# Prompt attention by head pairs on row halves, with the gated unit between the pairs, and the output projection between the samples

### What is the reference?

```python
def band_attention_prompt(q, k, v, rel_bias):        # chunks of 64, each reads itself and 8 before it
    s = einsum('bqhd,bkhd->bhqk', qc, kb) * scale + bias
    s = where(key_pos >= 0, s, NEG_INF)
    return einsum('bhqk,bkhd->bqhd', softmax(s), vb)

def band_attention_sample(q, k, v, cache_k, cache_v, rel_bias):   # 16 new rows on 512 cached + 16 own keys
    kk, vv = concatenate([cache_k, k], 1), concatenate([cache_v, v], 1)
    s = einsum('bqhd,bkhd->bhqk', q, kk) * ATT_HEAD_DIM ** -0.5 + bias
    return einsum('bhqk,bkhd->bqhd', softmax(s), vv)

def parallel_mixer_output(y_ssm, y_att, w_glu, out_norm_ssm, out_norm_att, w_out):
    val, gate = split(gelu(y_ssm) @ w_glu, 2)
    y_s = val * sigmoid(gate)
    cat = concatenate([rms_norm(y_s, out_norm_ssm), rms_norm(y_att, out_norm_att)], -1)
    return cat @ w_out
```

### What does the change do?

1. The gated unit's products leave their block and go between the head pairs: `gg` and `gv` in turn for pairs 0 to 7, `gs` for pairs 8 to 11 (`GLU_FILL`). ScalarE's tanh and VectorE's product move with them.
2. Scores are issued for two heads at once. The two heads stand on the two halves of the contraction rows, in chunks of 256 columns, in turn, and each writes its own bank.
3. A sample's scores use a query block of 32 columns for a head pair. The four pairs write four column quarters of the array and do not accumulate. The query blocks shrink from 4096 to 1024 columns. The first sample's scores come behind the last head pair's.
4. The output products stand between the steps of the samples, two for each sample (`OUT_FILL`). The square sums go by row tile between head pairs; those of the sample rows come last, with an `ss` product of their own.
5. The memory keys are loaded and normalized inside the sample loop. SP loads w11 earlier and the first memory keys and values later, ahead of w12.
6. `keep_running` issues 128-column products of the identity, whose results are overwritten: 18 before the last routing product, 16 before the ranks, 8 before the tables, 20 before the first expert turn and 7 before its gate products.

```diff
+NPU = len(PROMPT_UNITS) // 2
+
+GLU_FILL = {m: [(("gg", "gv")[m % 2], m // 2)] if m < 8 else [("gs", m - 8)] for m in range(12)}
+
+OUT_FILL = [[]] + [[("oS", i), ("oA", i)] for i in range(8)] + [[("oS", 8)], [("oS", 9)]]
...
-    for c in range(4):
-        o += [("gg", c), ("gv", c)]
-
     o += [("S", 0), ("S", 1)]
-    o += [("gs", c) for c in range(4)]
-    n = len(PROMPT_UNITS)
-    for i in range(n + 4):
-        if 2 <= i < n:
-            o.append(("S", i))
-        if 0 <= i - 2 < n:
-            o.append(("PT", i - 2))
-        if i >= 4 and (i - 4) % 2 == 1 and i - 4 < n:
-            o.append(("PV", (i - 4) // 2))
+    for m in range(NPU + 2):
+        if m + 1 < NPU:
+            o += [("S", 2 * m + 2), ("S", 2 * m + 3)]
+        if m + 1 == NPU:
+            o += [("sA", 0), ("sB", 0)]
+        o += GLU_FILL.get(m, [])
+        if m < NPU:
+            o += [("PT", 2 * m), ("PT", 2 * m + 1)]
+        if 0 <= m - 1 < NPU:
+            o.append(("PV", m - 1))
+    o.append(("ss", 0))
     for b in range(NB + 3):
-        if b < NB:
+        if 0 < b < NB:
             o += [("sA", b), ("sB", b)]
+        o += OUT_FILL[b]
         if 0 <= b - 1 < NB:
             o += [("sPa", b - 1), ("sPb", b - 1)]
         if 0 <= b - 2 < NB:
             o.append(("sPV", b - 2))
         if 0 <= b - 3 < NB:
             o.append(("sO", b - 3))
-    for t in range(NT + 1):
-        if t < NT:
-            for c in range(2):
...
+        def keep_running(ps, n):
+
+            for _ in range(n):
+                nc.tensor.matmul(ps[:, 0:P], ident, ident, start=True, stop=True)
+
...
+            def glu_products(products):
+                for kind, c in products:
+                    if (kind, c) == ("gg", 0):
+                        w_at(4)
+                        pe.wait_ge(S["gelu_step"], 4)
+                    if kind == "gs":
+                        ps = claim(pe, ("gs", c))
+                        for j, o in enumerate((512, 0)):
+                            for k in range(4):
+                                last = nc.tensor.matmul(ps[:, j * P:(j + 1) * P], wg[:, k, o + c * P:o + (c + 1) * P],
+                                                        yT[:, k, TP:T], start=(k == 0), stop=(k == 3))
+                        last.then_inc(product_ready, 1)
+                    else:
+                        o = 512 if kind == "gg" else 0
+                        dense((kind, c), lambda k: wg[:, k, o + c * P:o + (c + 1) * P], lambda k: yT[:, k, 0:TP], TP, 4)
 
             pe.wait_ge(drained["qkT"], 10)
...
-            def scores(i):
-                t, h = PROMPT_UNITS[i]
-                ps = claim(pe, ("S", i))
-                lo = HD * (h % 2)
-                nc.tensor.matmul(ps[:, 0:P * (t + 1)], qT[lo:lo + HD, h // 2, tok(t)], kT[lo:lo + HD, h // 2, 0:P * (t + 1)],
-                                 start=True, stop=True).then_inc(product_ready, 1)
+            def scores(m):
+
+                t, h = PROMPT_UNITS[2 * m]
+                two = [claim(pe, ("S", 2 * m + h2)) for h2 in range(2)]
+                n = P * (t + 1)
+                for c0 in range(0, n, 256):
+                    c1 = min(c0 + 256, n)
+                    for h2 in range(2):
+                        lo = HD * h2
+                        ins = nc.tensor.matmul(two[h2][:, c0:c1], qT[lo:lo + HD, h // 2, tok(t)], kT[lo:lo + HD, h // 2, c0:c1],
+                                               start=True, stop=True)
+                        if c1 == n:
+                            ins.then_inc(product_ready, 1)
 
             scores(0)
-            scores(1)
-            for c in range(4):
...
+            def sample_scores(b):
+
+                ps = claim(pe, ("sA", b))
+                pe.wait_ge(S[f"kc{b % 2}"], 16 * (b // 2 + 1))
+                for a in range(NPAIR):
+                    last = nc.tensor.matmul(ps[32 * a:32 * a + 32, :], qblk[:, b, a, :], kc[b % 2][:, a, :], start=True, stop=True)
+                last.then_inc(product_ready, 1)
+                ps = claim(pe, ("sB", b))
+                for a in range(NPAIR):
+                    last = nc.tensor.matmul(ps[32 * a:32 * a + 32, 0:P], qblk[:, b, a, :], kT[:, a, TP:T], start=True, stop=True)
+                last.then_inc(product_ready, 1)
+
+            def out_products(products):
+                for kind, i in products:
+                    wo = w_at(9 + i % 2, i < 2)
+                    k0, src = (0, ysT) if kind == "oS" else (4, yaT)
+                    pe.wait_ge(S["branch_scaled"], 2 * NT if (kind, i // 2) == ("oA", NT - 1) else 2 * NT - 1)
+                    dense((kind, i), lambda k: src[:, k, tok(i // 2)], lambda k: wo[:, k0 + k, :], 512, 4)
+
+            def square_sums(i, columns):
...
+            BRANCH = {6: (1, 0), 8: (0, 0), 9: (0, 1), 10: (1, 1), 11: (0, 2), 12: (0, 3), 13: (0, 4), 14: (1, 2)}
...
+            for m in range(NPU):
+                attn_out(2 * m)
+                attn_in(2 * m + 2)
+                attn_out(2 * m + 1)
+                if m + 1 < NPU:
+                    attn_in(2 * m + 3)
+                glu_rows(GLU_FILL.get(m, []))
+                if m >= 2:
+                    pv_out(m - 2)
+                if m in BRANCH:
+                    branch_sums(*BRANCH[m])
+                    branch_scale(*BRANCH[m])
+            pv_out(NPU - 2)
+            pv_out(NPU - 1)
+            branch_sums(1, 3)
+            branch_scale(1, 3)
...
+            for b in range(1, NB + 1):
+                attn_out(n + b - 1)
+                if b == 1:
+                    done(dve, ("ss", 0))
+                    ps = bank(("ss", 0))
+                    link(v.tensor_scalar(ssg[:, 0:NT], ps[:, 0:NT], 1.0 / 16, None, ALU.mult))
+                    v.tensor_copy(ssg[:, NT:2 * NT - 1], ps[:, NT:2 * NT - 1]).then_inc(drained["ss"], 1)
+                if b >= 2:
+                    dve.wait_ge(S["rstd_g_ready"], 1)
+                    out_rows("oS", b - 2)
+                    out_rows("oA", b - 2)
+                if b < NB:
+                    attn_in(n + b)
+                if b >= 3:
+                    spv_out(b - 3)
+                if b == 4:
+                    mem_key_sums()
+                if b >= 6 and b < 8:
+                    dve.wait_ge(S["mk_factor"], 1)
+                    mem_key_rows(2 * (b - 6))
+                    mem_key_rows(2 * (b - 6) + 1)
+            out_rows("oS", 7)
...
 
+            load_w(11)
+            done(sp, ("oA", 9))
             load_mem_keys(0)
             load_mem_values(0)
-            load_w(11)
             load_w(12)
             load_w(13)
             load_mem_keys(1)
```

More of the change, by code:

```diff
@@ new lines, in _ @@
+            out_rows("oS", 7)
+            out_rows("oA", 7)
+            spv_out(NB - 2)
+            out_rows("oS", 8)
+            spv_out(NB - 1)
+            branch_sums(1, NT - 1)
+            branch_scale(1, NT - 1)
+            out_rows("oS", 9)
+            for i in range(4):
+                turn_out("x1T", i, norm_mem)
+            done(dve, ("ss", 1))
+            v.tensor_copy(ssg[:, 2 * NT - 1:2 * NT], bank(("ss", 1))[:, 2 * NT - 1:2 * NT]).then_inc(drained["ss"], 1)
+            dve.wait_ge(S["rstd_g_ready"], 2)
@@ L2044, in _ @@
+            out_rows("oA", 8)
+            out_rows("oA", 9)
+            for i in range(4, 10):
+                turn_out("x1T", i, norm_mem)
             done(dve, ("oA", 9))
```

320 lines of the change are left out of this document (136 added, 184 removed).

### What did one profiled run look like?

The page is one execution under the profiler, slowest core; times in us unless marked ns, Lnnn a source line. Parts: engine busy times, 40 slices in busy tenths (PEclk is TensorE's granted clock), DMA queues, the critical chain, the costliest instruction groups (busy, mean ns, idle before and its releaser), DMA issues.

```text
span 1099.9 us, 12521 instructions
## 1 busy us (share of the span) xinstructions
PE 965.8 (88%) x4646; PEld 543.5 (49%) x4646; DVE 423.2 (38%) x1067; ACT 201.2 (18%) x450; POOL 165.5 (15%) x197
## 2 busy tenths in 40 slices
PE   6999988997989977899999898999569999978780
PEld 2444464554454445544544584455445655555350
DVE  1723647644344466426433441124462111101114
ACT  2311140214133322200100132101101111111110
POOL 0223100000024422200011231000011111111000
PEclk9999988998975599899999899999769999999895
DMA  9641325245540026720400516740429999999917
GB/s 360 258 56 57 84 89 160 96 144 186 203 153 1 1 77 230 270 112 39 189 2 1 191 65 263 303 192 39 191 70 418 424 424 424 423 424 423 385 55 295
DMA packets 43420, 213.91 MB, mean 194 GB/s; under 512 B 7632, under 2 KB 14296, under 8 KB 30864
## 3 DMA queue, kind: packets, MB, share of 16 engines
q1 hardware_dynamic: 33648, 188.56, 43.9%
q0 software_dynamic: 8992, 21.93, 6.2%
q10 hardware_dynamic: 720, 2.62, 0.6%
HBM read 196.41 MB, written 24.01 MB: 200 GB/s over the span
## 4 chain that ended last, share of the span: by engine, by line
PE 72%; DMA 14%; DVE 7%; SPq 2%; issue 2%; ACT 1%; POOL 1%; POOLq 0%; DVEq 0%; ACTq 0%
PE banks L776 33%; PE banks L517 9%; DMA arena<-in_exp_gu 9%; PE banks L529 4%; PE banks L927 3%; PE banks L806 3%; PE banks L944 2%; SPq L675 2%; DVE arena L1607 2%; DMA arena<-in_ck_t 2%; PE banks L962 1%; DMA arena<-moe_scratch 1%; PE banks L1082 1%; PE banks L972 1%; PE banks L1111 1%
## 5 line engine op out<-in xcount | busy, mean ns | idle before, releaser
L776 PE MATMUL banks<-arena 128*128 128x512 f32 (+1 forms) x976 | 418.5, 584 | 5.1 <-DVE arena L2051 3.0
L776 PEld LDWEIGHTS banks<-arena 128*128 128x128 f32 x976 | 183.1, 192 | 209.2 <-issue 204.5
L517 PE MATMUL banks<-arena 128*64 128x256 f32 (+1 forms) x1024 | 141.3, 394 | 19.0 <-DMA arena<-in_exp_gu 15.6
L517 PEld LDWEIGHTS banks<-arena 128*64 128x64 f32 (+1 forms) x1024 | 100.2, 152 | 66.5 <-issue 33.8
L1607 DVE TENSOR_TENSOR arena<-arena 128x16 f32<-128x16 f32 (+16 forms) x225 | 91.9, 409 | 87.8 <-ACT arena L1374 35.2
L529 PE MATMUL banks<-arena 128*64 128x512 f32 (+1 forms) x256 | 69.7, 600 | 9.0 <-ACT arena L1446 9.0
L1533 POOL TENSOR_SCALAR arena<-arena 128x128 f32<-128x128 f32 (+4 forms) x40 | 49.7, 1243 | 130.5 <-DVE arena L1896 130.5
L2307 DVE SCALAR_TENSOR_TENSOR arena<-arena,banks 128x256 f32<-128x256 f32 x19 | 8.0, 421 | 153.2 <-ACT arena L1441 153.2
L1569 POOL DMA_INDIRECT moe_scratch<-arena,out_idx x19 | 19.1, 1006 | 222.8 <-ACT arena L1451 222.8
L1482 POOL TENSOR_SCALAR arena<-arena 128x2 f32<-128x2 f32 (+4 forms) x30 | 6.3, 209 | 299.4 <-DVE arena L1800 114.8
L806 PE MATMUL banks<-arena 128*128 128x512 f32 x80 | 37.4, 629 | 9.8 <-DMA arena<-in_dense_w 8.3
(11 more groups left out here) (279 smaller groups left out, 962.3 us busy)
## 6 DMA issues: line engine op xcount, KB each, us to landing
arena<-in_exp_gu SPq DMA_DIRECT2D x32, 2048.0 KB, 24.8
arena<-in_exp_dn SPq DMA_DIRECT2D x32, 1024.0 KB, 25.7
arena<-in_dense_w SPq DMA_DIRECT2D x14, 2048.0 KB, 9.8
arena<-in_ck_t SPq DMA_DIRECT2D x8, 1024.0 KB, 7.2
arena<-in_cv SPq DMA_DIRECT2D x8, 1024.0 KB, 5.7
arena<-in_cmk_t SPq DMA_DIRECT2D x8, 1024.0 KB, 6.8
arena<-in_cmv SPq DMA_DIRECT2D x8, 1024.0 KB, 5.3
arena<-in_x_rows SPq DMA_DIRECT2D x2, 2560.0 KB, 14.0
```

What stands on the lines that cost most here:

```text
L517: last = nc.tensor.matmul(banks[r0:r0 + n, 2 + half, 0:FF], x[:, k, r0:r0 + n], w[:, k, half * FF:(half + 1) * FF], start=(k == 0), stop=( ...
L776: last = nc.tensor.matmul(ps[:, 0:n], lhs(i), rhs(i), start=(i == 0), stop=(i == k - 1))
```

### What were the times without the change?

| | us |
|---|---|
| median of three runs | 1102.1 (1100.19 to 1103.55) |
| the profiled execution | 1101.64 |
| its span | 1099.9 |
| PE busy | 965.8 (88%) |
| VectorE, ScalarE, GpSimd busy | 423.2, 201.2, 165.5 |
| mean granted PE clock | 0.917 |
| DMA | 213.91 MB, 194 GB/s |

### Did it help?

The kernel now needs 3.3% less time.

The changed kernel takes 1062.9 us (median of four runs, 1062.0 to 1067.9) against 1101.1 for the kernel before: ratio 0.967, 95% interval 0.965 to 0.969. Predicted were 1060 us, 1040 to 1084. Its profiled execution took 1061.95 us, span 1060.1. Time and range hold, but two terms of the sum were wrong by 8 and 10 us and cancelled.

What follows compares the result with a forecast made beforehand. TensorE was taken as the bound, partly at the lower clock, then the expert weight-load stream. Gains of 37 - 0.7 - 0.5 + 5.4 = 41.2 us against 1101.6 gave 1060 us, range 1040 to 1084.

Steps and rivals of the forecast that it cites:

- Attention stretch: Gated products between head pairs and paired scores: last prompt values end at about 383.5 us instead of 395.5.
- the eight last pairs: Head pairs from pair 8: 6.0 us each at full clock, 8.4 for five at the lower clock, 12 us added.
- my 5.9 us of VectorE for a pair: From pair 8 VectorE is the limit: softmax work 3.1, values copy 0.29, square sums 2.4 us.
- The case that the prediction priced at 7 us more: Attention: by the skill's rule transposes do not count for the clock, so all eight last pairs run slow.
- Sample stage: Key product 1.4 us instead of 4.43, output products between samples; x1T done near 505 us, 37 us earlier.
- The failed step: w12: Behind x1T: w12, queued behind two 1 MB memory loads, arrives 0.5 us late for the second query product.
- The end: Keep-running products before routing, ranks, tables and first expert unit: 5.4 us gained, from 2 lost to 6 gained.
- B: Score row halves or sample quarters do not overlap with 512-column streams: 1078 to 1087 us; chance 0.10.
- D: Clock stays low from the first pair to x1T, making the kernel slower: 1185 us; chance 0.04.
- C: Clock falls in the first pairs and stays low in the attention: 1099 us, no change; chance 0.08.
- E: Gain does not reach the end, since loads are the bound from elsewhere: near 1095 us; chance 0.03.
- A: Clock stays up throughout, saving 12 us in attention and 6 in the sample stage: 1042 us; chance 0.17.

Runs made afterwards that it cites:

- run 3: Changed kernel plus identity products in TensorE's waits of the last four head pairs and ahead of the square sums: 1053.1 us, ratio 0.957 to the kernel before.
- run 4: Changed kernel with all twelve gated-product groups in the first three head pairs, four each: 1083.9 us, ratio 0.987 to the kernel before.
- run 2: Changed kernel with VectorE's memory-key work placed ahead of its wait for the sample's output turn: 1054.3 us, ratio 0.960 to the kernel before.
- run 5: Changed kernel with a sample's four head pairs writing the same column quarter, so one after another: 1074.8 us, ratio 0.978 to the kernel before.
- run 10: Changed kernel with the eighteen output products between samples, and their drains, moved behind the last sample: 1083.6 us, ratio 0.984 to the kernel before.
- run 11: Changed kernel with w12 loaded first and awaited at the second query product, memory-key work early, identity products in late pairs: 1034.7 us, ratio 0.940.
- run 1: Changed kernel with w12 loaded ahead of the memory keys and values: 1051.9 us, ratio 0.957 to the kernel before.
- run 9: Changed kernel with TensorE waiting for w12 ahead of the second memory query product, not the first: 1056.2 us, ratio 0.962 to the kernel before.
- run 12: As run 11, but without the 69 keep-running identity products; those in the last four head pairs stay: 1037.4 us, ratio 0.944.
- run 7: Changed kernel without its 69 keep-running identity products: 1064.7 us, ratio 0.967 to the kernel before.
- run 8: Changed kernel with w12 loaded first, memory-key work early and identity products in the last four head pairs: 1036.5 us, ratio 0.942.

### Why the prediction held, and where it did not

**Attention stretch: direction right, 106.5 us forecast, 98.9 measured.** The first turn came 6.2 us after the first gated product (6.4 forecast). From there to the turn of pair 3 it was 17.5 us for 14.7: the forecast held these pairs at full clock, but pair 1's gated product ran at the lower one (6.35 us), behind the wait for the first turn. Pairs 4 to 7 took 21.5 for 21.6. The mis-sized term is the eight last pairs, 6.0 us each and five of them at 8.4, 60 us in all: they took 45.8. Only four had no gated product (12 to 15); 8 to 11 took 4.7 to 5.3 us at the upper clock, and the slow ones 7.0 to 7.7. I had seen that the short pairs would lose the clock, but had counted one among them that has a small gated product, and my 5.9 us of VectorE for a pair was too much: from 321 to 341 us, with such products and square sums, it was busy for 4.7 us a pair. Against that, from the last pair's turn to the last value it was 7.8 us for 3.3, with a wait of 2.58 us for GpSimd and two pairs' values at the lower clock (3.63 us). The case that the prediction priced at 7 us more, that turns do not count as work for the clock and all eight last pairs are slow, did not come about; four were slow, but the other four had products between, so it is not tested. Run 3 shows that the clock in the last pairs follows what TensorE has to do between the heads, and run 4 that the gain goes with the place of the products.

**Sample stage: 121.5 forecast, 121.4 measured.** Key product 1.06, waits of 5.50 and 3.25 us (5.2 and 3.1 forecast), the lower clock behind them. Run 2 shows the cause of the two waits, run 5 the overlap, run 10 that the filling decides.

**The failed step: w12.** The prediction let w12 be awaited at the second query product and come 0.5 us late (its own terms, 12 against 5 + 6.9, give 0.1). This became 9.7 us, and 1.6 more in the products behind it at the lower clock (22.5 us for the first 48, 20.9 in run 11). I read what the product reads and not where the code waits: `wq = [w_at(11), w_at(12)]` stands ahead of the first product. The load, too, was mis-sized: it landed 14.2 us after the last output product (506.38 less 492.13), for 12. Runs 1 and 9 show that the load's place or the wait's place, either one, removes 8 us.

**The end: 5.4 forecast, 3.6 measured.** 3.0 come up to the first expert product. The 2.0 us that this product gains (7.13 for 9.09) are kept only up to the last weight loads. Behind the last wait for one, the product runs slower than it did before (8.81 us for 7.13), and 0.6 is left. The stream itself is 41 us earlier and bound by the DMA engines, 1.01 busy from 811 to 934 us. The product behind the last such wait, in the changed kernel and before:

```profile
1004.63 8.81 PE L523 MATMUL banks<-arena 128*64 128x256 f32 x64 [2.54 <-DMA arena<-in_exp_gu]
```

```profile
1046.00 7.13 PE L517 MATMUL banks<-arena 128*64 128x256 f32 x64 [1.83 <-DMA arena<-in_exp_gu]
```

The changed kernel need not be slow there: run 1, where TensorE has the same program, has 7.13 us at 998.05, behind a wait of 1.25. All fourteen profiles fall into these two kinds: behind waits of 1.21 to 1.83 us it takes 7.13, behind 2.06 to 2.76 us 8.67 to 8.81. With the identity products the end is 286.0 to 286.4 us in the first kind and 287.6 to 288.1 in the second; without them it is 288.4 (run 12) and 289.9 (run 7), 2 us more in each. So the 2.0 were gained as forecast, and the changed kernel's profile lost 1.7 of them at that product. What makes a profile one kind or the other was not tried.

**Rivals.** B falls by run 5 for the quarters and by the 1.07 us of a score pair for the row halves, D and C by the clock of 0.96 up to 346 us (C's fall did come, for one pair), E by the end that moved with the first expert product. A was half true: the clock stayed up longer than I took it to, and run 3 keeps it up through the last pairs, though not behind the square sums. The two errors, 7.6 us too much for the attention (itself 14 too much in the last eight pairs, less 7 too little at pair 1 and at the end) and some 10 too little for w12, and 2.6 us from the first part, are why 1060 was near. It is luck in part.

### What carries over to other kernels?

Spread independent long matmuls over the steps of a chain in which each engine waits for the one before, instead of running them in a block. Taking that place back cost 20 us in each of the two stages here; taking back the overlap of the quarters cost 9.5. Then look for what of a slow engine's side work stands between a wait and a drain that TensorE needs, and put it ahead of the wait. Read every wait at the line where the code has it, with its whole list of semaphores, and ask which loads its queue issues first.

### What did the hardware show?

- Two heads on row halves overlap fully in either order of issue (1.07 us for both, 1.05 for one). Four products of 32 columns on different quarters take 0.88 us to the next work, on the same quarter some 3.4 (the estimate of run 5).
- A clock loss without a gap. In run 8 TensorE was busy without a gap from 362.40 us on, with identity products ahead of the one-column sums (369.91 to 371.95) and quarters behind them; the granted clock then fell to its lower level and cost the next products 1.7 us (8.83 for 7.13). Run 3 shows the same (8.83 from 375.27). Whether the sums or the short quarter products bring it about was not tried.

```profile
369.90:372.00 2.10, 2.10 (x24) 2.08 (x26) 0.73 (x3) 0.00 (x0) 1.24 (x1) 1.00 0.06 18
372.00:373.20 1.20, 1.20 (x18) 0.40 (x17) 0.44 (x3) 0.00 (x0) 1.03 (x3) 1.00 0.00 0
373.20:375.00 1.80, 1.80 (x6) 0.80 (x3) 1.63 (x6) 0.00 (x0) 1.64 (x1) 0.50 0.47 96
```
